# Attention heads taken in pairs: scores issued side by side, one copy and one scaling for two heads, in a two-block transformer kernel

**Profiler page.** One profiled execution on the slowest core, in us unless ns is written; L12 is line 12 of the kernel. 1 busy time (PEld: TensorE's weight loads), 2 busy tenths in 40 slices (PEclk: granted clock), 3 DMA queues, 4 the chain that ended last, 5 costly groups with the idle time before them and its releaser, 6 DMA issues.

```text
span 2563.5 us, 24410 instructions
## 1 busy us (share of the span) xinstructions
PE 2188.4 (85%) x8028; PEld 1307.0 (51%) x8028; DVE 1470.4 (57%) x3374; ACT 656.3 (26%) x1548; POOL 1179.5 (46%) x1128
## 2 busy tenths in 40 slices
PE   7999999999999989889887777777777777777786
PEld 6776788777887867666642222222222222222232
DVE  2524313366566443658997776477764677644545
ACT  3224432341021144551311222122222121221211
POOL 5211214120000122212657777777777777777665
PEclk9999999999999999899999999999999999999999
DMA  4222133135554222115989999999999999999998
GB/s 138 78 65 67 38 127 107 42 131 172 197 197 148 85 96 82 50 56 218 329 332 409 409 409 410 409 409 410 409 410 409 409 388 409 409 410 409 404 355 335
DMA packets 175021, 665.27 MB, mean 260 GB/s; under 512 B 19633, under 2 KB 20161, under 8 KB 168513
## 3 DMA queue, kind: packets, MB, share of 16 engines
q0 software_dynamic: 147456, 536.94, 53.2%
q1 hardware_dynamic: 27456, 127.00, 14.3%
HBM read 661.76 MB, written 2.10 MB: 259 GB/s over the span
## 4 chain that ended last, share of the span: by engine, by line
PE 41%; POOL 26%; DMA 10%; DVE 10%; issue 10%; ACT 2%; SPq 0%; DVEq 0%; ACTq 0%; POOLq 0%
POOL area L570 14%; POOL weights L561 12%; PE bank L1060 9%; PE bank L1061 9%; PE bank L1062 9%; DMA weights<-in_peer_u,scratch 5%; DMA area<-in_peer_v,scratch 4%; DVE weights L1958 4%; PE bank L1107 2%; PE bank L1163 2%; PE bank L1462 1%; PE bank L1237 1%; PE bank L1218 1%; PE bank L1124 1%; PE bank L1146 1%
## 5 line engine op out<-in xcount | busy, mean ns | idle before, releaser
L1462 PE MATMUL bank<-area,gain_row 128*128 128x512 f32 x1888 | 921.3, 612 | 292.9 <-DMA area<-in_peer_v,scratch 250.4
L1958 DVE CUSTOM_DVE_ANT_0 weights<-weights,bank 128x1024 f32<-128x1024 f32 x504 | 605.4, 1219 | 381.1 <-DMA weights<-in_peer_u,scratch 378.8
L1462 PEld LDWEIGHTS bank<-area,gain_row 128*128 128x128 f32 x1888 | 322.6, 189 | 885.2 <-ACT gain_row L944 507.8
L561 POOL DMA_INDIRECT weights<-in_peer_u,scratch x504 | 482.7, 958 | 208.6 <-issue 145.8
L570 POOL DMA_INDIRECT area<-in_peer_v,scratch x512 | 490.5, 958 | 175.0 <-issue 141.9
L484 POOL CAST weights_split<-weights 128x2048 fp32r<-128x2048 f32 x25 | 48.0, 1919 | 837.6 <-DMA weights<-in_w_in 501.7
L944 ACT ACTIVATE gain_row<-ident,scratch 128x128 f32<-128x128 f32 x472 | 188.2, 401 | 945.4 <-PE bank L1462 945.4
L1060 PE MATMUL bank<-h_T_high,weights_split 128*128 128x512 f32 (+1 forms) x544 | 211.2, 388 | 0.4 <-POOL weights_split L485 0.4
L1061 PE MATMUL bank<-h_T_low,weights_split 128*128 128x512 f32 (+1 forms) x544 | 209.6, 385 | 0.0
L1062 PE MATMUL bank<-h_T_high,weights_split 128*128 128x512 f32 (+1 forms) x544 | 209.5, 385 | 0.0
L1576 DVE CAST weights_split<-weights 128x2048 fp32r<-128x2048 f32 x41 | 50.4, 1230 | 207.7 <-DMA weights<-in_w_ff 123.4
(11 more groups left out here) (312 smaller groups left out, 2666.0 us busy)
## 6 DMA issues: line engine op xcount, KB each, us to landing
weights<-in_w_ff SPq DMA_DIRECT2D x32, 1024.0 KB, 5.5
scratch<-in_w_ada SPq DMA_DIRECT2D x48, 512.0 KB, 6.8
weights<-in_w_in SPq DMA_DIRECT2D x22, 1024.0 KB, 5.4
area<-in_w_pq SPq DMA_DIRECT2D x4, 2048.0 KB, 9.1
area<-in_peer_v,scratch POOLq DMA_INDIRECT x512, 13.7
weights<-in_peer_u,scratch POOLq DMA_INDIRECT x504, 13.7
weights<-in_w_mk SPq DMA_DIRECT2D x4, 1024.0 KB, 4.9
weights<-in_w_out SPq DMA_DIRECT2D x4, 1024.0 KB, 6.0
```

The lines of the kernel that those rows point to most:

```text
L561: pool.indirect_dma_start(up_slot(b, r), None, A["peer_u"], index).then_inc(u_landed[k], 16)
L1462: ins = pe.matmul(bank[half][:], wdiag[:, (done + i) % 4, :], vring[r % RING][:, half * COLS:(half + 1) * COLS], start=(first and i == 0), ...
L1958: dve.tensor_tensor_reduce(out=up_slot(b, r), in0=up_slot(b, r), in1=token[b][:], scale=1.0, scalar=0.0, op0=ALU.mult, op1=ALU.add, accum_ ...
```

**Old kernel.**

| | us |
|---|---|
| time, median of 3 runs | 2573.63 (2563.76 to 2580.86) |
| span of the profiled execution | 2563.5 |
| PE busy (matmuls) | 2188.4 (85%) |
| DVE busy | 1470.4 (57%) |
| ACT busy | 656.3 (26%) |
| POOL busy | 1179.5 (46%) |
| fox scores, first to last matmul L1124 | 92.0 to 213.4 |
| chk scores, first to last matmul L1130 | 218.2 to 272.9 |
| mem scores, first to last matmul L1133 | 440.8 to 467.0 |
| swa scores, first to last matmul L1136 | 980.8 to 1083.9 |

**Task.**

```
# 1 "fox": 8 heads of 64, causal, with a forgetting bias; c = cumsum(log_sigmoid(f_logit)) for each head
logits = q @ k.T * 64**-0.5 + c[q, None] - c[None, k];  y = softmax(causal(logits)) @ v
# 2 "chk": 8 heads of 64, causal by chunks of 64, with a table of relative positions
logits = q @ k.T * 64**-0.5 + rel_bias[head, clip(q - k, -128, 128)];  y = softmax(masked(logits)) @ v
# 3 "mem": 4 heads of 256 over 256 memory rows, no bias
# 4 "swa": second block, 8 query heads of 64 on 2 key/value heads, window 128, a sink logit for each head
y = softmax(concat(window(q @ k.T * 64**-0.5), sink))[..., :-1] @ v
```

**Modification.**

- A step is now a pair of heads and a block: 16 fox, 16 chk, 8 mem and 16 swa steps. The two heads of a pair have their queries and keys in partitions 0 to 63 and 64 to 127, and their score matmuls are issued one behind the other, into the two banks of a PSUM pair.
- PE's order in a step is scores of s, product of s-2, transposes of s-1, then the woven group. Scores of s wait for the exponentials of s-1 in fox, of s-2 elsewhere.
- ACT does the first head's exponential of s, one copy of both heads' transposed probabilities of s-1, and the second head's exponential of s. DVE divides both heads with one tensor_tensor, and takes both reciprocals at once.
- The chk bias is added in place in PSUM, and ACT reads it from there.
- `head_decays` is gone: eight constant selectors (ones in one head's rows, `selones`) are made once, and the bias matmuls use the common c with a selector.

```diff
-U_FOX, U_CHK, U_MEM, U_SWA, U_END = 0, 32, 64, 80, 112
-
-
-def unit(u):
-
-    if u < U_CHK:
-        return "fox", u // NB, u % NB, (u % NB + 1) * P
-    if u < U_MEM:
-        return "chk", (u - U_CHK) // NB, u % NB, (u % NB + 1) * P
-    if u < U_SWA:
-        return "mem", (u - U_MEM) // NB, u % NB, MEM
-    return "swa", (u - U_SWA) // NB, u % NB, (P if u % NB == 0 else 2 * P)
+
+S_FOX, S_CHK, S_MEM, S_SWA, S_END = 0, 16, 32, 40, 56
+
+
+def heads_of(s):
+
+    b = s % NB
+    if s < S_MEM:
+        first = 2 * ((s - (S_CHK if s >= S_CHK else S_FOX)) // NB)
+        return ("chk" if s >= S_CHK else "fox"), (first, first + 1), b, (b + 1) * P
+    if s < S_SWA:
+        first = 2 * ((s - S_MEM) // NB)
+        return "mem", (first, first + 1), b, MEM
+    first = (s - S_SWA) // NB
+    return "swa", (first, first + SWA_HEADS // 2), b, (P if b == 0 else 2 * P)
...
-        cposh = [AREA[:, 12800 + 256 * i:13056 + 256 * i].bitcast(BF16) for i in range(2)]
-        cnegh = [AREA[:, 13312 + 256 * i:13568 + 256 * i].bitcast(BF16) for i in range(2)]
+        clow = AREA[:, 12800:13056].bitcast(BF16)
+        selones = AREA[:, 15872:16384].bitcast(BF16).rearrange("p (h c) -> p h c", h=HEADS)
...
-        prob, probT, biased = (SCR[:, lo:lo + n].rearrange("p (a b) -> p a b", b=COLS)
-                               for lo, n in ((0, 2048), (2048, 1024), (3072, 1024)))
-
-        def score_bank(u):
-
-            return bank[(2, 7)[u % 2]] if u < U_CHK or u >= U_SWA else bank[(0, 1, 2, 7)[u % 4]]
+        prob = SCR[:, 0:2048].rearrange("p (a b) -> p a b", b=COLS)
+
+        def turned_probs(s):
+
+            lo, width = (2048 + 1024 * (s % 2), COLS) if s < S_MEM else (2048 + 512 * (s % 2), HALF)
+            return SCR[:, lo:lo + 2 * width].rearrange("p (a b) -> p a b", b=width)
+
+        def score_pair(s):
+
+            t = pair[1 + s % 2 if s >= S_SWA else 1 if s < S_CHK else (s + 1) % 2]
+            return t.rearrange("p (i c) -> p i c", i=2)[:, :, 0:heads_of(s)[3]]
+
+        def turn_pair(s):
+
+            t = pair[2] if s < S_SWA else bank[7]
+            return t.rearrange("p (i c) -> p i c", i=2)[:, :, 0:heads_of(s)[3]]
+
+        def mix_bank(s):
+
+            return bank[6 + s % 2] if s < S_SWA else bank[6]
...
-                for u in range(lo, hi + 4):
-                    v = u - 4
-                    if v >= lo:
-                        n = unit(v)[3]
+                def exponential(s, i):
+                    kind, heads, b, n = heads_of(s)
+                    u = 2 * s + i
+                    act.wait_ge(mx_ready, u + 1)
+                    if i == 0 and s - 2 >= lo:
+                        act.wait_ge(pt_done, s - 1)
+                    if kind == "swa":
+                        act.activation(skx[:, u:u + 1], sinks[:, heads[i]:heads[i] + 1], ACT.Exp, bias=nmax[:, u:u + 1])
+                    act.activation(prob[:, u % 4, 0:n], score_pair(s)[:, i, :], ACT.Exp, bias=nmax[:, u:u + 1],
+                                   accum_out=rsum[:, u:u + 1]).then_inc(p_ready, 1)
+
+                for s in range(lo, hi + 2):
+                    if s < hi:
+                        exponential(s, 0)
+                    v = s - 1
+                    if lo <= v < hi:
                         act.wait_ge(pt_done, v + 1)
                         if v - 2 >= lo:
                             act.wait_ge(pv_done, v - 1)
-                        act.copy(probT[:, v % 2, 0:n], bank[3 + v % 2][:, 0:n]).then_inc(pt_ready, 1)
+                        act.copy(turned_probs(v)[:, :, 0:heads_of(v)[3]], turn_pair(v)).then_inc(pt_ready, 1)
+                    if s < hi:
+                        exponential(s, 1)
                     if woven is not None:
-                        woven(u)
-                    if u < hi:
-                        kind, h, b, n = unit(u)
-                        src = biased[:, u % 2, 0:n] if kind == "chk" else score_bank(u)[:, 0:n]
-                        act.wait_ge(mx_ready, u + 1)
-                        if u - 4 >= lo:
-                            act.wait_ge(pt_done, u - 3)
-                        if kind == "swa":
-                            act.activation(skx[:, u:u + 1], sinks[:, h:h + 1], ACT.Exp, bias=nmax[:, u:u + 1])
-                        act.activation(prob[:, u % 4, 0:n], src, ACT.Exp, bias=nmax[:, u:u + 1],
-                                       accum_out=rsum[:, u:u + 1]).then_inc(p_ready, 1)
+                        woven(s)
...
-                def scores(u):
-                    kind, h, b, n = unit(u)
-                    ps = score_bank(u)[:, 0:n]
-                    if kind in ("fox", "swa"):
-                        if u - 2 >= lo:
-                            pe.wait_ge(p_ready, u - 1)
-                    elif u - 4 >= lo:
-                        pe.wait_ge(p_ready, u - 3)
+                def scores(s):
+                    kind, heads, b, n = heads_of(s)
+                    ps = score_pair(s)
+                    if s == S_CHK + 1:
+                        pe.wait_ge(proj_out, G_CHK + 12)
+                    before = s - 1 if s <= S_CHK else s - 2
+                    if before >= lo:
+                        pe.wait_ge(p_ready, 2 * (before + 1))
                     q = slice(b * P, (b + 1) * P)
-                    if kind == "fox":
-                        r = slice((h % 2) * HD, (h % 2 + 1) * HD)
-                        pe.wait_ge(head_ready, h + 1)
-                        pe.matmul(ps, fqT[r, h // 2, q], fkT[r, h // 2, 0:n], start=True, stop=False)
-                        pe.matmul(ps, cposh[h % 2][0:72, q], onesb[0:72, 0:n], start=False, stop=False)
-                        pe.matmul(ps, onesb[0:72, 0:P], cnegh[h % 2][0:72, 0:n], start=False, stop=False)
-                        ins = pe.matmul(score_bank(u)[:, n - P:n], identb[:], winb[:, P:2 * P], start=False, stop=True)
-                    elif kind == "chk":
-                        r = slice((h % 2) * HD, (h % 2 + 1) * HD)
-                        ins = pe.matmul(ps, cqT[r, h // 2, q], ckT[r, h // 2, 0:n], start=True, stop=True)
-                    elif kind == "mem":
-                        for c in range(2):
-                            ins = pe.matmul(ps, mqT[:, 2 * h + c, q], mkT[:, 2 * h + c, :], start=(c == 0), stop=(c == 1))
-                    else:
-                        r = slice((h // 4) * HD, (h // 4 + 1) * HD)
-                        pe.matmul(ps, aqT[r, h % 4, q], akT[r, (b + 1) * P - n:(b + 1) * P], start=True, stop=False)
-                        ins = pe.matmul(ps, identb[:], winb[:, 2 * P - n:2 * P], start=False, stop=True)
-                    ins.then_inc(sc_done, 1)
-
-                def turn(u):
-                    n = unit(u)[3]
-                    pe.wait_ge(p_ready, u + 1)
-                    if u - 2 >= lo:
-                        pe.wait_ge(pt_ready, u - 1)
-                    for j in range(n // P):
-                        ins = pe.transpose(bank[3 + u % 2][:, j * P:(j + 1) * P], prob[:, u % 4, j * P:(j + 1) * P], ident[:])
+                    if kind == "mem":
+                        for i, h in enumerate(heads):
+                            for c in range(2):
+                                ins = pe.matmul(ps[:, i, :], mqT[:, 2 * h + c, q], mkT[:, 2 * h + c, :], start=(c == 0), stop=(c == 1))
+                            ins.then_inc(sc_done, 1)
+                        return
+
+                    for i, h in enumerate(heads):
+                        r = slice(i * HD, (i + 1) * HD)
+                        if kind == "fox":
+                            pe.matmul(ps[:, i, :], fqT[r, h // 2, q], fkT[r, h // 2, 0:n], start=True, stop=False)
+                        elif kind == "chk":
+                            pe.matmul(ps[:, i, :], cqT[r, h // 2, q], ckT[r, h // 2, 0:n], start=True, stop=True).then_inc(sc_done, 1)
+                        else:
+                            pe.matmul(ps[:, i, :], aqT[r, heads[0], q], akT[r, (b + 1) * P - n:(b + 1) * P], start=True, stop=False)
+                    for i, h in enumerate(heads):
+                        if kind == "fox":
+                            blocks = ps[:, i, :].rearrange("p (j c) -> p j c", c=P)
+                            pe.matmul(blocks, cpos[0:72, q], selones[0:72, h:h + 1, :].broadcast_to([72, n // P, P]), start=False, stop=False)
+                            pe.matmul(ps[:, i, :], selones[0:72, h, :], cneg[0:72, 0:n], start=False, stop=False)
+                            pe.matmul(ps[:, i, n - P:n], identb[:], winb[:, P:2 * P], start=False, stop=True).then_inc(sc_done, 1)
+                        elif kind == "swa":
+                            pe.matmul(ps[:, i, :], identb[:], winb[:, 2 * P - n:2 * P], start=False, stop=True).then_inc(sc_done, 1)
+
+                def turn(s):
+                    n = heads_of(s)[3]
+                    pe.wait_ge(p_ready, 2 * s + 2)
+                    if s - 1 >= lo:
+                        pe.wait_ge(pt_ready, s)
```

(179 more changed lines are left out.)

71 lines of the change are left out of this document (31 added, 40 removed).

**Predicted.** TensorE was taken to bound the first two attention stages, so only less TensorE time counts. Scores 14, coarser handovers -3, window scores 5, fewer handovers 3: 19 us off 2573.63, so 2555 us, between 2537 and 2575.

**Outcome.** The kernel now needs 1.3% less time.

The changed kernel took 2536.32 us (median of 4 runs, 2530.5 to 2548.7) against 2569.18 us for the kernel before on the same chip: a ratio of 0.9872, 95% interval 0.9843 to 0.9901, so about 33 us or 1.3% less. The profiled execution is the slowest of the four, with a span of 2546.7 us; the other three had spans of 2528.5 to 2538.4 us.

What follows compares the result with a forecast made beforehand.

Steps and rivals of the forecast that it cites:

- The bound: First two attention stages: TensorE busy 125.96 of 126 and 56.53 of 58 us; removing other engines' work worth next to nothing.
- three pass times for a pair in place of four: Scores: a pair falls from 2.1 to 1.5 us, 30%, 7 us in each of the first two stages.
- The window stage: Sliding-window attention: 5 us saved on the 16 blocks' scores and 3 us more by fewer handovers.
- fewer handovers: Sliding-window stage: fewer handovers between engines save 3 us beyond the scores' 5 us.
- the waits on the exponentials: Sliding-window stage: TensorE's waits on the exponentials put at 4.3 us, beside 7.7 us on the copies.
- Coarser handovers cost 3 us: Second stage: both exponentials before both transposes, one two-bank copy before both products; 3 us back, no projections to hide them.
- The strongest way to the other side: Halves don't overlap; handovers cost 6 us in second stage, 8 in window stage, clock falling earlier: 2588 us; slower: chance 0.10.

**Why the prediction was wrong in size.**

**What set the outcome.** The kernel gained 33 us (2569.18 to 2536.32 us), where 19 were predicted, just outside the range (2537 to 2575). The main cause is that TensorE works on both row halves at once when two 64-row score matmuls of different halves follow each other: a pair of heads at 512 columns takes 1.13 us for its four passes, one head took 1.12 for two. With the two heads' scores kept apart, the first stage (fox) goes back from 112.8 to 125.9 us and the window stage (swa) from 95.9 to 102.4, and four steps of the second stage (chk) at full clock take 14.77 us in place of 11.34. So the overlap is worth 13 us in the first stage, 6.5 in the window stage and 14 in the second as long as the clock is at 2.4 GHz. That these add up to 33 us like the kernel's gain is chance: another 14 us came in the window stage, the coarser handovers took 3 back in the second, and there the profiled execution lost 22 us to a wait and the clock behind it.

**The bound.** That TensorE bounds the attention stages, and that fewer copies and scalings on the other engines are worth next to nothing, held: with two copies and two scalings for each pair put back (and still one signal for each pair) the kernel took 2538.03 us. With the halves packed it is no longer the bound of the second stage: there with the wait removed TensorE is busy for 48.82 of 56.30 us, at a clock of 0.98.

**The term that failed.** The prediction counted three pass times for a pair in place of four and one fixed part saved, 30% of the scores, 7 us in each of the first two stages and 5 us in the window stage. The pair takes two pass times, half of the scores: 13 us in the first stage, 14 in the second at full clock, 6.5 in the window stage. That the halves overlap was right; the assumption that the second head's first pass must wait for the first head's had no row behind it.

**The window stage.** Predicted was 8 us less, measured 20.2 (116.1 to 95.9). Beside the 6.5 us of overlap there are 14 us that remain with the halves apart (102.4 us), where the prediction had 3 us for fewer handovers. This is the second term that was mis-sized. Before, a group of projection matmuls came only in every second unit, and the unit between had nothing to cover its copy; now each of the first twelve steps has one. With the halves apart TensorE idled 6.1 us in the stage in place of 12.0, and ran about 17 us at 1.2 GHz in place of 31, which is worth up to 7. The prediction priced this from the waits alone, without the clock. It took 4.3 us for the waits on the exponentials, which is what the weight loads waited; the matmuls waited 3.5. How the 14 us divide between the order and the number of handovers was not isolated.

**The second stage.** "Coarser handovers cost 3 us" held in size: at full clock four steps with the halves apart take 14.77 us against 14.0 before, 0.8 us, times four. What the prediction did not see is that the changed order leaves a 1.95 us wait of TensorE at the second step of this stage, for a projection bank that ScalarE empties only after both exponentials of the stage's first step. In the profiled execution the clock fell to 1.2 GHz right there, and the stage took 78.6 us, more than the 66.4 of before, in place of 56.3 with the wait removed. Over the four timed runs this cost little: without the wait the median was 2531.86 us, a ratio of 0.9850 against 0.9872, with overlapping intervals.

**The strongest way to the other side** was named as no overlap at all, with 2588 us, of which 6 us were lost in the second stage and 8 in the window stage. The kernel with the halves apart took 2608.01 us, but the loss lies elsewhere: the window stage gained 14 us (116.1 to 102.4), and the second stage lost 49 (66.4 to 115.8), nearly all of it by the clock (mean 0.53). With the wait removed as well it still took 2592.68 us, and the clock fell in the second stage again.

**Open.** That a wait is enough for the fall in this stage is shown: with one wait of 1.83 us in the kernel before, it took 2608.07 us. That it is necessary is not so: with the halves apart and the wait removed, the clock fell some 30 us later (at 255 us in place of 225), where no wait of its matmuls was longer than 0.48 us, while in the kernel before, with single heads' scores and TensorE busy for 56.53 of 58 us, it held. Why it came back by 220 us with two copies and two scalings and stayed low for 48 us in the changed kernel and for 99 in the kernel before with the wait is not explained by these runs. They show only where it came back: at the end of a packed 512-column pair in the first two, and with the first 128-row, 256-column matmuls behind the stage in all three traces with single heads' scores in which it had fallen in mid-stage.

**What to carry to other kernels.**

Where the contraction is 64 rows and TensorE is the bound, put operands of two independent matmuls in the two halves of the partitions and issue them back to back (here into different banks); the second took no time of its own (1.13 us against 1.12), and with other matmuls between the two the gain was gone (112.8 back to 125.9 us). Price such a change by what the pair takes (here the time of one), and then look for the waits that a coarser loop leaves at the seams between stages: a bank emptied too late cost 22 us in one execution, and moving that one instruction ahead cost nothing. In stages of many short matmuls, read the granted clock by window before anything else: with one wait of 1.83 us put into such a stage the kernel took 35 us more.

**What the runs showed of the hardware.**

- Two 64-row float32 matmuls in opposite row halves overlap fully, with their weight loads: four passes at 512, 384, 256 and 128 columns took 1.13, 0.92, 0.70 and 0.49 us, two passes of one head 1.12, 0.91, 0.70 and 0.48; four loads took 0.30 us, two 0.29.
- One idle stretch of TensorE of 1.83 us, between short matmuls, was followed by 99 us at 1.2 GHz; it made the kernel 35 us longer. A busy TensorE by itself did not bring the clock back: it was busy for 10.00 of every 10 us from 230 to 310 us at a granted clock of 0.50, and the clock came back at about 325 us, within a microsecond of the first matmuls of 128 rows and 256 columns (324.5 us).
- The way in is not only a long wait: with TensorE busy 9.05 to 9.53 us of each 10 the clock held for 30 us, and then fell, with no wait above 0.48 us.
